# Hybrid attention and DeltaNet block: input projection by token blocks, convolution read from PSUM, low parts of the weights on VectorE

## The chip, the cores and the metric

One Trainium2 chip, all 8 cores, one launch. Each core runs the same program on its own window of tokens and there is no exchange between cores. The metric is the device time of the slowest core in microseconds (us), here 1190.95 us as the median of 3 runs.

## The reference, cut to what matters

```python
h = rms_norm(x, norm_mix_g[l])            # x: 2048 tokens x 1024
proj = h @ w_in[l]
(qa, ka, va, qi, ki, wi, qb, kb, vb, zb, bb, ab) = jnp.split(proj, SPLIT_POINTS, axis=-1)
...
qkv = jax.nn.silu(causal_depthwise_conv(jnp.concatenate([q, k, v], axis=-1), conv_w))   # 4 taps
...
x = x + jnp.concatenate([o_a, o_b], axis=-1) @ w_out[l]
h = rms_norm(x, norm_ffn_g[l])
x = x + jnp.square(jax.nn.relu(h @ w_ff1[l])) @ w_ff2[l]
return rms_norm(x, norm_final_g)
```

`rms_norm` scales each token by 1/sqrt(mean square) and each channel by a gain. The change lies in the first two lines and in the convolution with its SiLU. `o_a` is attention over selected keys, `o_b` the gated DeltaNet; both read the projection.

## The kernel before, in words

`program` runs three functions one after the other: `norm_and_projection`, `deltanet_and_selection` and `attention_and_mlp`. Each ends when all its engines are done and its stores have landed. The first one writes the projection to a DRAM tensor, `projT`, in 27 chunks of 128 output channels, tokens along the free axis; only it is changed.

Each fp32 product is made of three matmuls over rounded parts: a value is a high part (a copy to fp32r, made by ScalarE) and a low part (value minus high part). For each of the 8 slices of 128 input channels (KC = 8) TensorE does high x high, high weight x low token, low weight x high token (lines 314 to 316). A chain of these 24 matmuls fills one PSUM bank for 128 output channels and up to 512 tokens. I call it a wide unit with 512 tokens and a narrow one with the 260 that a core needs of its own 256 tokens (4 more for the convolution's reach, HALO).

**Tokens first.** The window of 2048 tokens is taken in 8 blocks of 256 (XB). For each: ScalarE squares it (L219), VectorE adds the squares (L180, L181), TensorE sums over partitions with a matrix of ones (L296), ScalarE takes the root by Ln and Exp (L240, L243), VectorE multiplies by gain and root (L189), ScalarE rounds to the high part (L229), GpSimd subtracts for the low part (L166). Both parts of all 2048 tokens stay in SBUF (`xh`, `xl`). The chains of the first two chunks follow the blocks (`project(b - 3)`).

**Then chunks.** The outer loop runs over the chunks, the inner one over the 4 blocks of 512 tokens. Eleven chunks are made for all tokens (44 wide units), 16 for the own tokens (16 narrow units). Each weight chunk is loaded once, 27 loads of 512 KB (L124, SyncE's queue). ScalarE makes its high part (L225), GpSimd its low part (L160), three slots deep. ScalarE copies each PSUM bank to `stage` (L279). For a convolution chunk VectorE then runs four taps over the 2048 tokens of `stage` (L203, L205), ScalarE applies SiLU (L256) and issues the store to `projT` from its own queue (L258; L287 for the chunks without convolution).

The order of the work on each engine is written out by hand; between engines there are semaphores, and an engine that waits holds up all that is behind it in its own order. SyncE's queue also loads five small constants and writes zeros to two DRAM tensors (L138, L142) after the seventh weight load.

```python
for c in range(2, N):
    w_load(c)
    if c == 6:
        for n in "ident triu strict upper_far off16".split():
            sp.dma_start(early[n][:, :], a[n]).then_inc(early_in, 16)
```

## Time and profile before

| what | us |
|---|---|
| median of 3 runs (1190.2 to 1190.96) | 1190.95 |
| the profiled execution, whole | 1192.69 |
| its span on core 3, the slowest | 1190.6 |
| spans of the eight cores | 1176.7 to 1190.6 |
| `norm_and_projection` on core 3, to the first instruction of the next function | 370.06 |

The profile is of one execution, read on core 3. A row of busy time counts instructions, not waiting; matmul records overlap, so TensorE's pace is read from the distance of their starts. PEclk is the clock that TensorE was granted, 1.00 for the higher of its two levels (2.4 GHz), 0.50 for the lower (1.2 GHz).

### The profile page before, as it was taken

How to read it: one execution, taken by the hardware profiler on the slowest of the kernel's cores; microseconds unless marked ns; L12 is line 12 of the kernel's file. 1: busy time of each engine (PE TensorE's matmuls, PEld its weight loads, DVE VectorE, ACT ScalarE, POOL GpSimd, SP SyncE). 2: the span in 40 equal slices, each digit the busy share in tenths (PEclk: the TensorE clock that was granted, in tenths of full speed). 3: DMA queues.
4: the chain of work that ended last, by engine and by line, in shares of the span. 5: the costliest groups of instructions: out<-in, count | busy, mean ns of one | idle time of the engine just before them, and what ended most of it. 6: DMA issues, size and time to landing. Idle time of an engine off the chain costs nothing. (4 is left out here: it accounts for less than half of the span.)

```text
span 1190.6 us, 16351 instructions; the slowest of 8 cores (1176.7 to 1190.6 us)
## 1 busy us (share of the span) xinstructions
PE 929.7 (78%) x5861; PEld 808.1 (68%) x5861; DVE 715.2 (60%) x1145; ACT 571.4 (48%) x953; POOL 464.3 (39%) x617
## 2 busy tenths in 40 slices
PE   0368989999994236887776677774789898999997
PEld 0257878888884214766666577673567688999996
DVE  3873245433330456676999987786788735555543
ACT  3443132322221225566788888722576645445443
POOL 1544112223220348656688866511010033444440
PEclk9979999999997558998899999987899998999999
DMA  5232422333313982224687442200400053555551
GB/s 141 71 106 104 138 93 62 111 113 108 114 63 99 210 229 57 57 68 96 152 230 185 117 113 58 60 21 17 196 18 1 1 163 121 195 178 178 185 190 50
DMA packets 119167, 133.10 MB, mean 112 GB/s; under 512 B 31808, under 2 KB 98848, under 8 KB 116640
## 3 DMA queue, kind: packets, MB, share of 16 engines
q1 hardware_dynamic: 115200, 118.42, 35.0%
q10 hardware_dynamic: 3888, 13.63, 2.9%
q8 instruction: 48, 0.79, 0.3%
q14 instruction: 31, 0.25, 0.1%
HBM read 106.83 MB, written 25.20 MB: 111 GB/s over the span
## 5 line engine op out<-in xcount | busy, mean ns | idle before, releaser
L1333 POOL TENSOR_TENSOR m_wl<-m_raw,m_wh 128x1024 fp32r<-128x1024 f32 x38 | 91.7, 2414 | 247.3 <-ACT m_wh L1490 247.3
L314 PE MATMUL ps<-xh,wh 128*128 128x512 f32 (+1 forms) x480 | 177.7, 370 | 7.7 <-POOL wl L160 5.2
L315 PE MATMUL ps<-xl,wh 128*128 128x512 f32 (+1 forms) x480 | 175.7, 366 | 0.0
L316 PE MATMUL ps<-xh,wl 128*128 128x512 f32 (+1 forms) x480 | 175.5, 366 | 0.0
L160 POOL TENSOR_TENSOR wl<-wraw,wh 128x1024 fp32r<-128x1024 f32 x18 | 49.6, 2755 | 187.2 <-ACT wh L225 187.2
L314 PEld LDWEIGHTS ps<-xh,wh 128*128 128x128 f32 x480 | 92.1, 192 | 23.3 <-POOL wl L160 5.8
L203 DVE TENSOR_SCALAR work<-stage,cw 128x2048 f32<-128x2048 f32 (+1 forms) x12 | 15.3, 1271 | 150.4 <-ACT stage L279 141.4
L315 PEld LDWEIGHTS ps<-xl,wh 128*128 128x128 f32 x480 | 91.9, 191 | 14.5
L316 PEld LDWEIGHTS ps<-xh,wl 128*128 128x128 f32 x480 | 91.7, 191 | 14.5
L1430 PE MATMUL m_ps<-m_ah,m_wh 128*128 128x256 f32 x320 | 93.9, 293 | 3.8 <-DVE m_al L1669 2.9
L1431 PE MATMUL m_ps<-m_al,m_wh 128*128 128x256 f32 x320 | 91.7, 287 | 0.0
L1432 PE MATMUL m_ps<-m_ah,m_wl 128*128 128x256 f32 x320 | 91.7, 287 | 0.0
L1490 ACT ACTIVATE m_wh<-m_raw 128x1024 fp32r<-128x1024 f32 x72 | 75.8, 1053 | 33.0 <-DMA m_raw<-w_units 32.7
L279 ACT ACTIVATE stage<-ps 128x512 f32<-128x512 f32 (+1 forms) x60 | 31.4, 539 | 119.5 <-PE ps L316 113.6
L728 POOL TENSOR_TENSOR g_sol<-g_sol,g_prod 32x14 f32<-32x14 f32 (+6 forms) x224 | 75.4, 337 | 17.6
L205 DVE SCALAR_TENSOR_TENSOR work<-stage,cw,work 128x2048 f32<-128x2048 f32 (+1 forms) x36 | 78.3, 2175 | 1.3
L726 POOL TENSOR_TENSOR g_prod<-g_sys,g_sol 32x14 f32<-32x14 f32 (+6 forms) x224 | 71.9, 321 | 17.5
L1430 PE MATMUL m_ps<-m_th,m_wh 128*128 128x256 f32 x256 | 72.5, 283 | 1.1 <-DVE m_tl L1676 1.1
L1116 DVE TENSOR_SCALAR_CACHE_REDUCE g_junk<-g_vals,g_trial 128x2048 int8<-128x2048 f32 x31 | 72.5, 2338 | 0.1
L1431 PE MATMUL m_ps<-m_tl,m_wh 128*128 128x256 f32 x256 | 72.4, 283 | 0.0
L1432 PE MATMUL m_ps<-m_th,m_wl 128*128 128x256 f32 x256 | 72.4, 283 | 0.0
L1430 PEld LDWEIGHTS m_ps<-m_ah,m_wh 128*128 128x128 f32 x320 | 62.4, 195 | 5.7 <-issue 2.9
(248 smaller groups left out, 2446.6 us busy)
## 6 DMA issues: line engine op xcount, KB each, us to landing
m_raw<-w_units SPq DMA_DIRECT2D x72, 512.0 KB, 4.1
wraw<-w_proj SPq DMA_DIRECT2D x18, 512.0 KB, 3.7
work<-xT SPq DMA_DIRECT2D x8, 1024.0 KB, 8.1
projT<-work ACTq DMA_DIRECT2D x8, 1024.0 KB, 4.1
g_kv<-projT SPq DMA_DIRECT2D x32, 256.0 KB, 5.4
g_rot<-projT SPq DMA_DIRECT2D x41, 128.0 KB, 6.3
g_rot<-projT SPq DMA_DIRECT2D x20, 256.0 KB, 6.2
work<-w_proj SPq DMA_DIRECT2D x9, 512.0 KB, 4.0
```

Of the source, the lines that this page charges most:

```text
L205: ins = nc.vector.scalar_tensor_tensor(out=conv_acc[:, n % 2, 0:w], in0=stage[:, u, first + j:first + j + w], scalar=cw[:, k, j:j + 1], in ...
L314: nc.tensor.matmul(acc, high[:, kc, :], part(xh, kc), start=(kc == 0), stop=False)
L315: nc.tensor.matmul(acc, high[:, kc, :], part(xl, kc), start=False, stop=False)
L316: last = nc.tensor.matmul(acc, low[:, kc, :], part(xh, kc), start=False, stop=(kc == KC - 1))
L726: st.do(nc.gpsimd.tensor_tensor(part, n[:, j + 1:, j:j + 1].to_broadcast(shape), sol[:, j:j + 1, 0:j].to_broadcast(shape), ALU.mult))
L728: ins = nc.gpsimd.tensor_tensor(sol[:, j + 1:, 0:j], sol[:, j + 1:, 0:j], part, ALU.subtract)
L1116: pick.do(nc.vector.tensor_scalar(low, s, own(trial).bitcast(fp32), None, ALU.is_ge, ALU.add, accum_out=own(count)))
L1333: engine.tensor_tensor(wl[:, n % RING, :], raw[:, n % RAW, :], wh[:, n % RING, :].bitcast(fp32), ALU.subtract).then_inc(done, 1)
L1430: nc.tensor.matmul(dst, hi, x_hi, start=first, stop=False)
L1431: nc.tensor.matmul(dst, hi, x_lo, start=False, stop=False)
L1432: return nc.tensor.matmul(dst, lo, x_hi, start=False, stop=last)
L1490: nc.scalar.activation(wh[:, n % RING, :], raw[:, n % RAW, :], ACT.Copy).then_inc(w_hi, 1)
```

## The change

The outer loop now runs over blocks of 512 tokens, in two passes (`TokenPlan`). Pass 1 takes 4 blocks, the own one first: the indexer chunk, keys and values, 3 wide units for each block, and 4 narrow units (indexer queries) for the first. Its tokens are multiplied by the gain only; the root is applied to the result, when VectorE reads the bank (`evacuate`). Pass 2 takes the 4 blocks again, in order: 8 wide convolution units each, and for the last block 12 narrow units between them. There the tokens are loaded again and multiplied by gain and root (`scale`, the root spread into a PSUM bank). This makes 60 units, as before: 44 wide, 16 narrow.

Tokens no longer stay in SBUF: `x_raw` holds one block in 4 groups of 128 x 1024, `xh` and `xl` hold 12 slices of 512 (XR) for 8 in use. Weights are loaded once for each pass and block that uses them: 54 loads in place of 27, and 8 blocks of tokens of 2 MB in place of 8 of 1 MB. A convolution unit is read from PSUM: ScalarE makes the first tap (`first_tap`) and saves the last 3 columns in `tails`, VectorE adds three taps from the bank and, at the block's edge, three of 1 to 3 columns from `tails` (`taps`), ScalarE applies SiLU. All stores are issued by SyncE.

Every engine counts units in slots: slot s is about the time in which TensorE works on unit s. In slot s, VectorE evacuates or adds the taps of unit s-1 and makes the low part of the weight for unit s+2 (`splits_at`); `by_pool` gives False for each weight, so VectorE makes all 54 low parts. GpSimd makes the low parts of the tokens from the second block on, VectorE those of the first. The tokens of a block are prepared in the last two slots of the block before, two groups in each (`groups_at`), ahead of the taps in VectorE's order. The constants and zeros stand in SyncE's slot 20.

The diff, cut to its core (the removed lines are those printed above):

```diff
--- before.py
+++ after.py
@@ -48,284 +48,428 @@
...
+class TokenPlan:
...
+        conv = lambda first: [("conv", C_CONV + k, k) for k in range(first, first + B_HEADS)]
+        plain = lambda first, n: [("plain", first + k, 0) for k in range(n)]
+        indexer = plain(C_SMALL, 1)
+        keys_values = plain(C_KA, 1) + plain(C_VA, 1)
+        own_first = plain(C_QI, 4)
+        own_last = [x for three in zip(plain(C_QA, 4), conv(0), [("z", C_Z + k, 0) for k in range(4)]) for x in three]
+        self.NB = NB
+        self.blocks = [NB - 1] + list(range(NB - 1)) + list(range(NB))
+        self.loads, self.units = [], []
+        for kind in indexer + own_first + keys_values:
+            self.units.append((len(self.loads), 0, NB - 1, kind in own_first))
+            self.loads.append(kind)
+        again = len(self.loads)
+        self.loads += indexer + keys_values
+        for i in range(1, NB):
+            self.units += [(again + k, i, self.blocks[i], False) for k in range(3)]
+        for i in range(NB, 2 * NB):
+            long = conv(B_HEADS) + conv(2 * B_HEADS)
+            short = own_last if i == 2 * NB - 1 else []
+            for k, kind in enumerate(long):
+                for what in [kind] + short[3 * k // 2:3 * (k + 1) // 2]:
+                    self.units.append((len(self.loads), i, self.blocks[i], what in own_last))
+                    self.loads.append(what)
...
+    def splits_at(self, s):
+        return [n for n, first in enumerate(self.first_use) if max(first - 2, 0) == s]
+    def groups_at(self, s):
+        out = [(0, g) for g in range(4)] if s == 0 else []
+        for i in range(1, len(self.blocks)):
+            end = self.x_last[i - 1]
+            out += [(i, g) for g, at in enumerate((end - 1, end - 1, end, end)) if at == s]
+        return out
...
+    XR, WR, RAW, SR, CR, BANKS = 12, 4, 3, 4, 3, 5
...
+        by_pool = lambda n: False
+        lo_count = lambda n: sum(by_pool(i) == by_pool(n) for i in range(n + 1))
...
+        def x_low(eng, i, g):
+            engine, done = (nc.vector, xl_dve) if i == 0 else (nc.gpsimd, xl_pool)
+            eng.wait_ge(xh_done, 4 * i + g + 1)
+            at = x_slot(i, 2 * g)
+            engine.tensor_tensor(xl[:, at:at + 2], x_raw[:, g], xh[:, at:at + 2].bitcast(fp32), ALU.subtract).then_inc(done, 1)
...
+            def x_load(i, g):
+                if i:
+                    wait_x_low(sp, i - 1, g)
+                sp.dma_start(x_raw[:, g], xT[:, 2 * g:2 * g + 2, cols(i)]).then_inc(x_in[g], 16)
+            def w_load(n):
+                if n >= RAW:
+                    wait_low(sp, n - RAW)
+                sp.dma_start(w_raw[:, n % RAW], w_proj[plan.loads[n][1]]).then_inc(w_in[n % RAW], 16)
...
+            def store(u):
+                chunk, w, at = plan.loads[plan.units[u][0]][1], out_w(u), 512 * plan.units[u][2] + 512 - out_w(u)
+                to = projT[chunk, :, at:at + w]
+                if plan.kind[u] == "conv":
+                    n = plan.conv_at[u]
+                    sp.wait_ge(silu_done, n + 1)
+                    sp.dma_start(to, conv_out[:, n % CR, 0:w]).then_inc(conv_stored[n % CR], 16)
+                    return
...
+            for s in range(N + 3):
+                while n < len(plan.loads) and plan.first_use[n] - 4 <= s:
+                    w_load(n)
+                    n += 1
+                for i in range(1, NX):
+                    if s == plan.x_first[i - 1]:
+                        for g in range(4):
+                            x_load(i, g)
+                if s == 20:
+                    for name in "ident triu strict upper_far off16".split():
+                        sp.dma_start(early[name][:, :], a[name]).then_inc(early_in, 16)
                     sp.wait_ge(zeros_set, 1)
                     for u in range(2):
                         for to in blocks[1:3]:
                             sp.dma_start(whole(to[u]), zeros.rearrange("p (h c) -> p h c", h=B_HEADS)).then_inc(early_in, 16)
+                if 0 <= s - 3 < N:
+                    store(s - 3)
             sp.wait_ge(early_in, 16 * 9)
...
+            for s in range(N):
+                for i, g in plan.groups_at(s):
+                    if i:
+                        x_low(pool, i, g)
+                for n in plan.splits_at(s):
+                    if by_pool(n):
+                        split_low(pool, n)
...
+            def scale(i, g):
+                if i < NB:
+                    dve.wait_ge(sq_done, 4 * i + g + 1)
+                else:
+                    dve.wait_ge(x_in[g], 16 * (i + 1))
+                    dve.wait_ge(spread_done, i - NB + 1)
+                for k in (2 * g, 2 * g + 1):
+                    rows = x_raw[:, g, k % 2]
+                    if i < NB:
+                        nc.vector.tensor_scalar(rows, rows, gm[:, k:k + 1], None, ALU.mult).then_inc(scaled, 1)
+                    else:
+                        nc.vector.scalar_tensor_tensor(out=rows, in0=rows, scalar=gm[:, k:k + 1], in1=spread, op0=ALU.mult,
+                                                       op1=ALU.mult).then_inc(scaled, 1)
...
+            def taps(u):
+                n, k, w, acc = plan.conv_at[u], conv_k(u), out_w(u), acc_of(u)
+                halo, out, b = width(u) - w, conv_out[:, n % CR, 0:w], plan.units[u][2]
+                dve.wait_ge(const_in, 16)
+                dve.wait_ge(tap_done, n + 1)
+                for back in range(1, CONV):
+                    skip = 0 if halo else back
                     ins = nc.vector.scalar_tensor_tensor(
-                        out=conv_acc[:, n % 2, 0:w], in0=stage[:, u, first + j:first + j + w], scalar=cw[:, k, j:j + 1],
-                        in1=conv_acc[:, n % 2, 0:w], op0=ALU.mult, op1=ALU.add)
-                    if j < CONV - 1:
+                        out=out[:, skip:w], in0=acc[:, halo + skip - back:halo + w - back],
+                        scalar=cw[:, k, CONV - 1 - back:CONV - back], in1=out[:, skip:w], op0=ALU.mult, op1=ALU.add)
...
+                    dve.wait_ge(tail_done, last_tail)
+                tail = tails[:, b % 2, k]
+                for back in range(1, CONV):
+                    ins = nc.vector.scalar_tensor_tensor(out=out[:, 0:back], in0=tail[:, CONV - 1 - back:CONV - 1],
+                                                         scalar=cw[:, k, CONV - 1 - back:CONV - back], in1=out[:, 0:back],
+                                                         op0=ALU.mult, op1=ALU.add)
...
+            for s in range(N + 2):
+                if s - 1 in plan.by_dve_at:
+                    evacuate(s - 1)
+                for i, g in plan.groups_at(s):
+                    scale(i, g)
+                    if i < NB:
+                        add_squares(i, g)
+                    if i == 0:
+                        x_low(dve, i, g)
+                if s - 1 in plan.conv_at:
+                    taps(s - 1)
+                for n in plan.splits_at(s):
+                    if not by_pool(n):
+                        split_low(dve, n)
...
+            def square(i, g):
+                act.wait_ge(x_in[g], 16 * (i + 1))
+                if g == 0:
+                    if i:
+                        act.wait_ge(ss_done, i)
+                    to = sq_sum[:, :, :]
+                else:
+                    before = 3 * i + g - 2
+                    if before > 0:
+                        act.wait_ge(sq_added, before)
+                    to = sq[:, g % 2]
+                nc.scalar.activation(to, x_raw[:, g], ACT.Square).then_inc(sq_done, 1)
...
+            def x_high(i, g):
+                act.wait_ge(scaled, KC * i + 2 * g + 2)
+                for k in (2 * g, 2 * g + 1):
+                    if KC * i + k >= XR:
...
+            def split_high(n):
+                act.wait_ge(w_in[n % RAW], 16 * (n // RAW + 1))
+                if n >= WR:
+                    act.wait_ge(acc_done, plan.last_use[n - WR] + 1)
...
+            def first_tap(u):
+                n, k, w, acc = plan.conv_at[u], conv_k(u), out_w(u), acc_of(u)
...
+                act.wait_ge(const_in, 16)
+                if n >= CR:
+                    act.wait_ge(conv_stored[n % CR], 16 * (n // CR))
+                if u in plan.long_at:
+                    b = plan.units[u][2]
+                    nc.scalar.activation(tails[:, (b + 1) % 2, k], acc[:, 512 - (CONV - 1):512], ACT.Copy).then_inc(tail_done, 1)
+                nc.scalar.activation(conv_out[:, n % CR, 0:w], acc[:, width(u) - w:], ACT.Copy, scale=cw[:, k, CONV - 1:CONV]).then_inc(tap_done, 1)
...
+            def silu(u):
+                n = plan.conv_at[u]
+                act.wait_ge(conv_done, n + 1)
+                rows = conv_out[:, n % CR, 0:out_w(u)]
+                nc.scalar.activation(rows, rows, ACT.Silu).then_inc(silu_done, 1)
...
+            def spread_root(i):
+                act.wait_ge(scaled, KC * i)
+                act.wait_ge(rstd_done, NB)
+                nc.scalar.activation(spread, rstd[:, cols(i)], ACT.Copy).then_inc(spread_done, 1)
...
+            for s in range(N + 3):
+                if s - 1 in plan.conv_at:
+                    first_tap(s - 1)
+                if s - 1 in plan.by_act_at:
+                    evacuate(s - 1)
+                if s - 2 in plan.conv_at:
+                    silu(s - 2)
+                for i in range(NB):
+                    if s == plan.x_first[i] + 1:
...
+                    (i, first), (_, second) = groups
+                    if i < NB:
+                        square(i, first)
+                        square(i, second)
+                    elif first == 0:
+                        spread_root(i)
+                    x_high(i, first)
+                    x_high(i, second)
+                for n in plan.splits_at(s):
+                    if n:
+                        split_high(n)
         @block.tensor
...
+            def bank_free(u):
+                if u in plan.conv_at:
+                    pe.wait_ge(conv_done, plan.conv_at[u] + 1)
+                    if u in plan.long_at:
+                        pe.wait_ge(tail_done, plan.long_at[u] + 1)
...
+            def project(u):
+                n, i, b, is_own = plan.units[u]
+                wait_low(pe, n)
+                if u >= BANKS:
+                    bank_free(u - BANKS)
+                w = width(u)
+                acc, high, low = acc_of(u), wh[:, n % WR], wl[:, n % WR]
+                for k in range(KC):
+                    if u == plan.x_first[i] and k % 2 == 0:
+                        wait_x_low(pe, i, k // 2)
+                    part = lambda x: x[:, x_slot(i, k), 512 - w:512]
+                    nc.tensor.matmul(acc, high[:, k, :], part(xh), start=(k == 0), stop=False)
+                    nc.tensor.matmul(acc, high[:, k, :], part(xl), start=False, stop=False)
+                    last = nc.tensor.matmul(acc, low[:, k, :], part(xh), start=False, stop=(k == KC - 1))
+                    if u == plan.x_last[i] and k < XR - KC:
+                        last.then_inc(x_free, 1)
...
+            for u in range(N):
+                project(u)
+                for i in range(NB):
+                    if u == plan.x_first[i]:
+                        sum_squares(i)
```

## Rows read from the trace of the kernel before

**Rows 1.** Windows, core 3: busy us (records) of PE, PEld, DVE, ACT, POOL; PEclk, DMA share, GB/s.
```profile
5.00:15.00 10.00, 0.00 (x0) 0.00 (x0) 0.47 (x1) 1.91 (x1) 0.00 (x0) 1.00 0.97 231
107.00:367.00 260.00, 254.84 (x1295) 217.94 (x1296) 93.39 (x48) 73.71 (x97) 64.76 (x25) 0.99 0.31 108
118.00:124.00 6.00, 6.00 (x28) 4.99 (x27) 0.00 (x0) 2.05 (x3) 2.39 (x1) 1.00 0.88 311
1000.00:1160.00 160.00, 160.00 (x1335) 160.00 (x1335) 87.45 (x140) 77.95 (x110) 67.83 (x28) 1.00 0.57 185
```
**Rows 2.** Waits of TensorE, 17 to 107 us: us in total, times, longest.
```profile
PE ps L296 <- DVE work L181: 57.9, 7, 17.1
```
**Rows 3.** Timeline, ends of wide and narrow units by their evacuations, and of the function.
```profile
129.00 0.60 ACT L279 ACTIVATE stage<-ps 128x512 f32<-128x512 f32 x1 [4.78 <-PE ps L316]
134.44 0.60 ACT L279 ACTIVATE stage<-ps 128x512 f32<-128x512 f32 x1 [4.84 <-PE ps L316]
...
364.53 0.39 ACT L279 ACTIVATE stage<-ps 128x260 f32<-128x260 f32 x1 [2.31 <-PE ps L316]
...
367.38 0.39 ACT L279 ACTIVATE stage<-ps 128x260 f32<-128x260 f32 x1 [2.46 <-PE ps L316]
367.80 0.33 ACTq L287 DMA_DIRECT2D projT<-stage  x1
...
370.06 0.34 SPq L678 DMA_DIRECT2D g_rot<-projT  x1
```
**Rows 4.** Timeline of TensorE after a wait for a weight's low part.
```profile
170.59 0.50 PE L314 MATMUL ps<-xh,wh 128*128 128x512 f32 x1 [3.29 <-POOL wl L160]
...
172.09 0.63 PE L315 MATMUL ps<-xl,wh 128*128 128x512 f32 x1
172.51 0.63 PE L316 MATMUL ps<-xh,wl 128*128 128x512 f32 x1
```
**Rows 5.** DMA issues of the first 5 us: KB each, median us to landing.
```profile
work<-xT SPq DMA_DIRECT2D x2, 1024.0 KB, 12.7
wraw<-w_proj SPq DMA_DIRECT2D x1, 512.0 KB, 13.8
```
**Rows 6.** Groups by line and shape, 0 to 400 us: busy us, mean ns.
```profile
L225 ACT ACTIVATE wh<-wraw 128x1024 fp32r<-128x1024 f32 x18 | 19.1, 1059 | 8.4 <-ACT work L256 6.1 <-ACT stage L279 1.2 <-issue 1.1
L180 DVE TENSOR_TENSOR work<-work 128x1024 f32<-128x1024 f32 x8 | 9.8, 1220 | 15.0 <-ACT work L219 15.0
L203 DVE TENSOR_SCALAR work<-stage,cw 128x2048 f32<-128x2048 f32 x8 | 10.3, 1286 | 141.4 <-ACT stage L279 141.4
L160 POOL TENSOR_TENSOR wl<-work,wh 128x1024 fp32r<-128x1024 f32 x9 | 21.7, 2414 | 23.3 <-ACT wh L225 23.3
```
**Rows 7.** Single lines of VectorE: ns min/median/max, first and last start.
```profile
L1230 DVE SCALAR_TENSOR_TENSOR g_relu<-g_ps,g_gg,g_aq x2: 750/750/751, 798.4 to 820.2; 128x512 f32<-128x512 f32 x2
...
L1118 DVE SCALAR_TENSOR_TENSOR g_trial<-g_drop,g_trial x31: 159/160/2265, 574.5 to 777.1; 128x1 int32<-128x1 int32 x31
...
L205 DVE SCALAR_TENSOR_TENSOR work<-stage,cw,work x36: 483/2352/4374, 141.8 to 342.9; 128x2048 f32<-128x2048 f32 x24, 128x256 f32<-128x256 f32 x12
...
L1682 DVE TENSOR_TENSOR m_prob<-m_prob,m_ps x72: 406/421/422, 962.2 to 1179.0; 128x256 f32<-128x256 f32 x72
```
**Rows 8.** Timeline of GpSimd and VectorE side by side.
```profile
60.42 4.49 POOL L166 TENSOR_TENSOR xl<-stage,xh 128x2048 fp32r<-128x2048 f32 x1 [5.32 <-ACT xh L229]
60.57 4.62 DVE L181 TENSOR_TENSOR work<-work 128x256 f32<-128x256 f32 x1
```
**Rows 9.** DMA issues, 0 to 370 us: KB each, median us to landing.
```profile
wraw<-w_proj SPq DMA_DIRECT2D x18, 512.0 KB, 3.7
...
projT<-stage ACTq DMA_DIRECT2D x12, 128.0 KB, 3.6
```
**Rows 10.** Timeline of SyncE's queue, the first and the last of 9 issues.
```profile
117.98 0.59 SPq L138 DMA_DIRECT2D e_ident<-ident  x1
...
124.14 2.96 SPq L142 DMA_DIRECT2D y_dram<-zeros  x1
```

349 lines of the change are left out of this document (145 added, 204 removed).

## The prediction

> **What bounds the kernel now.** The cores' spans lie within 14 us, so one core speaks for all, and the change ends where `norm_and_projection` ends: at 370.06 us [rows 3]. I read that function in windows. From 107 to 367 us TensorE has 254.8 us of records in 260 at a clock of 0.99 [rows 1], and the wide units end 5.44 us apart, the narrow ones 2.85 [rows 3]: this stretch is TensorE's own work. All units together need 44 x 5.44 + 16 x 2.85 = 285.0 us. The function takes 370.1, and the other 85 us lie almost all ahead of 107 us, where TensorE waits 57.9 us for sums of squares [rows 2], because norm, gain and splitting stand ahead of every chain. The change goes for these 85 us. What it puts in their place is read from prices and from what waits for what.
>
> **The head.** The first unit needs four groups of tokens and one weight's low part. At the start, 1 MB of tokens lands after 12.7 us and 512 KB behind 2 MB after 13.8 [rows 5], at 231 GB/s [rows 1]. Now 512 KB of tokens come first, landing at about 10.5, the last group at about 17. VectorE's slot 0 holds, in order and four times, scale, add, low part: a low part or an addition over 1024 columns is 1.22 us [rows 6], a scaling of 512 about 0.45 (1.29 for 2048 [rows 6], with a fixed part). Followed through ScalarE's 1.06 us steps [rows 6], the group chains end at 27.5; only behind them stands the first weight's low part, 1.25. TensorE starts at 29. Its first eight or so matmuls come 0.42 apart in place of 0.23, as after an idle time before [rows 4]: 1.6 us. The four sums of squares, 512 wide, cost it about 0.7 each, 2.8 in all.
>
> **Pass 1.** A block is only 3 units, 16.3 us. ScalarE squares the next block only behind the root of this one, which waits for the sum after its first unit. From there to the point where TensorE wants the last group of tokens there are 12 us once the first square is out. In them VectorE and GpSimd work on operands that both lie in SBUF, and these exclude each other: an addition of 0.42 us took 4.62 while GpSimd's subtraction of 4.49 ran [rows 8, 7]. Four subtractions of 2.41 [rows 6], eight scalings and the additions (3 x 1.22 + 0.7) come to 17 us. So each of blocks 2 and 3 costs 4.6 us, the first 3.8 as its additions start earlier: 13.0. The other price, 0, would hold if the two engines took turns at no cost; the row excludes it.
>
> **Pass 2, between blocks.** A wide unit gives VectorE three taps from PSUM at 0.75 (the nearest row, 512 columns from PSUM [rows 7]), three tiny ones at 0.16 [rows 7] and a low part of 1.22; with 0.03 for each step 4.2 us. With ScalarE's first tap ahead of it, some 0.85, the low part for unit u+2 is ready 5.05 us after unit u-1 ended. A unit lasts 5.44: it fits, by 0.4. Inputs from PSUM are not held up by GpSimd: 72 such additions took at most 422 ns while GpSimd was 42% busy [rows 7, 1]. At a block's end the slot doesn't fit. Count from the end of the sixth unit. The spread root is there at 2.1, then VectorE scales two groups (4 x 0.7) to 4.9, adds taps to 7.3, waits with the tiny taps for GpSimd's second subtraction to 9.5 and has the next weight's low part at 11.3, when the next block should have begun at 10.9. The two other groups are scaled by 14.0, their high parts made by 15.1, their low parts at 16.2 and 18.6; TensorE wants them at 13.6 and 16.3, and starts the block's second unit at 20.4 instead of 16.3. That is 4.1 us; 3.4 at the entry from pass 1, and 2.5 to 3.3 more where VectorE is still late from before: 3.4, 7.4, 6.6 and 6.6, together 24.0. Bounds: 0, if the slack of two weights hid it all, and 40, if every lateness added up.
>
> **SyncE's queue.** It now issues everything: 54 weights, 8 blocks, 60 stores. At the first slot of a block it waits for the second weight's low part (20.4 by the count above), then issues 2 MB of tokens, and only then the store of a unit whose buffer (three of them) the first tap of the new block needs. Before, the stores left on ScalarE's queue. A 128 KB store lands after 3.6 us [rows 9]; loads issued behind 2 MB took 13.8, against 3.7 alone [rows 5, 9]. I take the second price: 2.6 MB at about 300 GB/s, between 231 and 311 [rows 1], and 2 more put the store at 32, the first tap at 33, the low part for the fourth unit at 37.3, and TensorE wants it at 31.3. That is 6 us, at two blocks (the first has free buffers, the last loads nothing): 12.0; lower bound 0. The trace has no store behind a load on one queue, so this is the least certain term. The Trainium skill (DMA: Bandwidth & Descriptors, Queues, rings and completion order) says that SyncE and ScalarE each have their own rings, taken in ring order, and that the DMA engines alternate between the rows; by it the moved stores wait as I say, and that no run here shows yet. The constants in slot 20, which cost SyncE 9.1 us [rows 10] and nobody anything, now delay a store and with it a tap: 2.7 us.
>
> **Clock.** After idle times of some 3 us TensorE may come back at its lower level [rows 4]. Nine gaps of 2 to 6 us, five of them at 1.6: 8.0; bounds 0 and 20.
>
> **Hidden.** ScalarE has 3.1 us of work in 5.44. Twice the weights make 193 GB/s in pass 2, where 185 over 160 us took 57% of the DMA time [rows 1]. VectorE's 54 low parts are 67 us beside TensorE; if GpSimd made them they would stand against VectorE's tiny taps instead. The last block has narrow units between wide ones and slack everywhere. The tail: before, 2.8 us from the last unit to the next function; now a SiLU and two stores more in line, 3.7.
>
> **Sum.** 29.0 + 285.0 + 2.8 + 1.6 + 13.0 + 24.0 + 12.0 + 2.7 + 8.0 + 3.7 = 381.8 us against 370.1: 11.7 us longer. The rest of the kernel is unchanged. The profiled execution took 1192.7 us as a whole, 2.1 beyond its span and 1.7 over the median, so it would become 1204.4, and the median 1202.6. The 85 us are spent as: 29 of start, 60 of stalls at block edges.
>
> **The rivals.**
> - *The edges are mostly covered (faster).* The mechanism is the lead of two weights between VectorE and TensorE. If scalings and low parts at an edge take 3 us less than I count, or GpSimd's subtractions slip in while VectorE reads PSUM, its lateness stays under the lead. Then a third of the 60 us of stalls is left: about 40 us less than the forecast, 1163. For it: in five of eight units VectorE is at 4.2 of 5.44, and it catches up. Against it: pass 1 has no lead to give, its 13 us are shared-access time. It decides from where the low part of a block's first weight is ready within 10.9 us. Chance 0.33.
> - *VectorE bounds all of pass 2 (slower still).* The margin is 0.4 us a unit. If each of its eight steps took 0.1 more, 24 wide units at about 6.1 would add 16, the edges grow, and 1224 results. Against it: the 0.75 and 0.16 rows are steady. Chance 0.15.
> - *The stores don't wait.* If stores pass the loads on the same queue, 12 us and two cold starts (3) go: 1187.6 to 1190, no or little difference. The same skill page (Rules for kernel authors) holds that spreading DMAs over queues saves only issue time; by that rule the move itself is free, and no run here shows it. Chance 0.14.
> - *The change does little because TensorE doesn't start early:* excluded, since the first unit waits for nothing that ends later than 30 us.
>
> **Numbers.** The forecast has 0.38, the rivals 0.33, 0.15 and 0.14. A measurement of this kernel tells about 0.2%, 2.4 us, from no change. Slower by over that: 0.38 x 0.9 + 0.15 + 0.14 x 0.2 = 0.52; within: 0.03 + 0.14 x 0.3 + a little of the first rival = 0.09; faster: 0.39. The likeliest case alone is 1190 to 1216. The range over the cases is 1160 to 1226: its low end leaves out the half of the first rival in which nearly all stalls vanish, but for what 29 us of start and 285 of work force; its upper end takes half of the second.
>
> **What would show it.** Right: TensorE's first matmul of a unit near 29 us; in pass 1 gaps of 3 to 5 us in the first unit of each block, released by GpSimd's low part of the tokens; in pass 2 gaps at each first unit released by a VectorE low part and GpSimd, and at the fourth unit by VectorE's low part, with ScalarE's first tap waiting for a DMA of `projT`; wide units 5.44 apart elsewhere. Wrong: wide units evenly over 5.6 apart (VectorE bounds), no DMA wait at the first tap (stores pass), or the function ending before 350 us.

## The result, and the profile after

The changed kernel takes 1211.24 us as the median of 4 runs (1208.12 to 1216.06), against 1190.95: ratio 1.0176, 95% interval 1.0128 to 1.0224. It is slower, by 1.3 to 2.2%. Executions in which all cores of a die had a lower clock than the others are left out of the medians, here and below. The profiled execution took 1213.49 us as a whole, its slowest core (7) spans 1211.7. The same function is read below on core 3 (span 1198.8), as before; core 7 differs from it by TensorE's clock, told further down.

The function ends, by the first instruction of the next one, at 374.3 to 389.6 us on the eight cores, median 381.9, where it was 362.4 to 370.1, median 365.4: 16.5 us longer. The rest of the kernel takes 817 to 819 us in both (medians). TensorE's first rows and, by ScalarE's reads, the ends of two undisturbed wide units, core 3 timeline of the kernel after:

```profile
24.41 0.77 PE L460 MATMUL ps<-xh,wh 128*128 128x512 f32 x1 [24.41 <-DVE wl L156]
24.98 0.63 PE L461 MATMUL ps<-xl,wh 128*128 128x512 f32 x1
```

```profile
142.13 0.17 ACT L368 ACTIVATE tails<-ps 128x3 f32<-128x3 f32 x1 [1.95 <-PE ps L462]
...
147.73 0.17 ACT L368 ACTIVATE tails<-ps 128x3 f32<-128x3 f32 x1 [3.38 <-PE ps L462]
```

The wait of 57.9 us [rows 2] is gone and TensorE starts at 24.4, but ScalarE's first taps, which follow each unit's end, are 5.60 us apart where undisturbed units were 5.44 apart [rows 3]. Waits, core 3, 0 to 385 us of the kernel after (total, times, longest):

```profile
ACT tails L368 <- DMA projT<-conv_out: 71.3, 16, 13.3
DVE conv_out L290 <- ACT conv_out L369: 59.0, 21, 10.5
PE ps L460 <- DVE wl L156: 46.1, 9, 24.4
```

The first tap waits 16 times for a store to free its buffer, up to 13.3 us; VectorE's taps wait for the first tap, and TensorE for the low part that stands behind the taps. Of TensorE's 46.1 us, 24.4 are the start and 7.4 this one, core 3 timeline:

```profile
196.73 0.17 ACT L368 ACTIVATE tails<-ps 128x3 f32<-128x3 f32 x1 [13.31 <-DMA projT<-conv_out]
```

```profile
183.34 1.96 SPq L177 DMA_DIRECT2D x_raw<-xT  x4
185.35 0.92 SPq L190 DMA_DIRECT2D projT<-conv_out  x1
187.09 0.34 SPq L182 DMA_DIRECT2D w_raw<-w_proj  x1
187.48 1.83 SPq L190 DMA_DIRECT2D projT<-conv_out  x1
```

```profile
201.86 0.79 PE L460 MATMUL ps<-xh,wh 128*128 128x512 f32 x1 [7.41 <-DVE wl L156]
202.45 0.63 PE L461 MATMUL ps<-xl,wh 128*128 128x512 f32 x1
202.88 0.63 PE L462 MATMUL ps<-xh,wl 128*128 128x512 f32 x1
```

DMA issues of 182 to 190 us (KB each, median us to landing):

```profile
x_raw<-xT SPq DMA_DIRECT2D x4, 512.0 KB, 9.0
w_raw<-w_proj SPq DMA_DIRECT2D x2, 512.0 KB, 7.1
projT<-conv_out SPq DMA_DIRECT2D x2, 256.0 KB, 11.2
```

SyncE issues the next block's 2 MB, and behind them two stores of 256 KB that take 11.2 us to land, against 3.6 for 128 KB before [rows 9]. The first of them lands at 196.63, and the tap that needs its buffer starts at 196.73.

In pass 1 the edge looks like this, the tokens of the fourth block on core 3, GpSimd and VectorE side by side, and the wait of TensorE in that block's first unit:

```profile
94.28 5.72 POOL L168 TENSOR_TENSOR xl<-x_raw,xh 128x1024 fp32r<-128x1024 f32 x2 [8.58 <-ACT xh L352]
101.45 2.60 POOL L168 TENSOR_TENSOR xl<-x_raw,xh 128x1024 fp32r<-128x1024 f32 x1 [1.45 <-ACT xh L352]
105.51 2.89 POOL L168 TENSOR_TENSOR xl<-x_raw,xh 128x1024 fp32r<-128x1024 f32 x1 [1.45 <-ACT xh L352]
```

```profile
96.13 4.15 DVE L259 TENSOR_SCALAR x_raw<-x_raw,gm 128x512 f32<-128x512 f32 x2
100.20 1.21 DVE L269 TENSOR_TENSOR sq_sum<-sq_sum,sq 128x1024 f32<-128x1024 f32 x1
101.34 3.00 DVE L259 TENSOR_SCALAR x_raw<-x_raw,gm 128x512 f32<-128x512 f32 x2
```

```profile
108.45 0.50 PE L460 MATMUL ps<-xh,wh 128*128 128x512 f32 x1 [2.68 <-POOL xl L168]
```

Two scalings need 0.88 us where GpSimd rests. Here they take 4.15 and end at 100.28, 0.28 after GpSimd's subtractions (94.28 + 5.72 = 100.00), and the next two 3.00, until 104.34 (101.45 + 2.60 = 104.05). The two engines go by turns: scaling, high part (ScalarE), subtraction, next scaling.

Where TensorE's time went and came from, as medians over the eight cores from the starts of its matmuls (idle ahead of the units named, us):

| | predicted | measured |
|---|---|---|
| first matmul | 29.0 | 24.8 |
| edges of pass 1 (units 7, 10, 13) | 13.0 | 4.5 + 3.6 + 5.0 = 13.1 |
| edges of pass 2 (units 16, 24, 32, 40) | 24.0 | 1.4 + 4.9 + 3.9 + 4.0 = 14.2 |
| of these the constants | 2.7, beside them | some 2 |
| fourth units (27 and 35) | 12.0 | 7.5 + 7.0 = 14.5 |
| cold matmuls, the first ones with them | 9.6 | 13.6 |
| pace of the units | 0 | 44 x 0.16 + 16 x 0.03 = 7.5 |

With the 285.0 of the units and the 2.8 of the sums of squares, as predicted, the measured column adds up to 375.5 at the last matmul, which started at 377.5; the 2 us left are shorter gaps. From the last matmul to the end of the function it took 4.4 us, where the forecast had 3.7 behind the last unit.

### The profile page after: what moved, and what is told of

The parts are those of the page before. It is cut to its first block and busy times, and to the rows that moved or that the text cites. A ratio compares the mean times of both kernels' runs of the same rounds, so it can differ in the third digit from the quotient of the medians.

```text
span 1211.7 us, 16851 instructions; the slowest of 8 cores (1186.6 to 1211.7 us)
## 1 busy us (share of the span) xinstructions
PE 960.0 (79%) x5853; PEld 826.8 (68%) x5853; DVE 806.6 (67%) x1367; ACT 615.6 (51%) x1048; POOL 430.5 (36%) x610
## 5 line engine op out<-in xcount | busy, mean ns | idle before, releaser
L460 PE MATMUL ps<-xh,wh 128*128 128x512 f32 (+1 forms) x480 | 191.5, 399 | 55.6 <-DVE wl L156 43.3
L462 PE MATMUL ps<-xh,wl 128*128 128x512 f32 (+1 forms) x480 | 186.3, 388 | 0.0
L461 PE MATMUL ps<-xl,wh 128*128 128x512 f32 (+1 forms) x480 | 186.3, 388 | 0.0
L460 PEld LDWEIGHTS ps<-xh,wh 128*128 128x128 f32 x480 | 99.7, 208 | 81.3 <-issue 26.2
L168 POOL TENSOR_TENSOR xl<-x_raw,xh 128x1024 fp32r<-128x1024 f32 x28 | 74.2, 2665 | 225.0 <-ACT xh L352 225.0
L290 DVE SCALAR_TENSOR_TENSOR conv_out<-ps,cw,conv_out 128x511 f32<-128x511 f32 (+3 forms) x108 | 77.6, 719 | 70.2 <-ACT conv_out L369 67.6
L461 PEld LDWEIGHTS ps<-xl,wh 128*128 128x128 f32 x480 | 99.8, 208 | 16.7 <-issue 1.3
L462 PEld LDWEIGHTS ps<-xh,wl 128*128 128x128 f32 x480 | 99.3, 207 | 16.7
L870 POOL TENSOR_TENSOR g_prod<-g_sys,g_sol 32x14 f32<-32x14 f32 (+6 forms) x224 | 74.4, 332 | 17.6
L156 DVE TENSOR_TENSOR wl<-w_raw,wh 128x1024 fp32r<-128x1024 f32 x54 | 70.3, 1304 | 11.7 <-ACT wh L358 11.7
L1575 PEld LDWEIGHTS m_ps<-m_al,m_wh 128*128 128x128 f32 x320 | 62.6, 196 | 0.2
```

The costliest lines, as they stand in the source:

```text
L168: engine.tensor_tensor(xl[:, at:at + 2], x_raw[:, g], xh[:, at:at + 2].bitcast(fp32), ALU.subtract).then_inc(done, 1)
L290: ins = nc.vector.scalar_tensor_tensor(out=out[:, skip:w], in0=acc[:, halo + skip - back:halo + w - back], scalar=cw[:, k, CONV - 1 - back ...
L460: nc.tensor.matmul(acc, high[:, k, :], part(xh), start=(k == 0), stop=False)
L461: nc.tensor.matmul(acc, high[:, k, :], part(xl), start=False, stop=False)
L462: last = nc.tensor.matmul(acc, low[:, k, :], part(xh), start=False, stop=(k == KC - 1))
L870: st.do(nc.gpsimd.tensor_tensor(part, n[:, j + 1:, j:j + 1].to_broadcast(shape), sol[:, j:j + 1, 0:j].to_broadcast(shape), ALU.mult))
```

## The experiments

Each time is a median, each ratio is against the kernel before in the same session. "End" is the last matmul of the projection, the median of eight cores: 362.2 before, 377.5 in the changed kernel.

**1. Six convolution buffers.**

```diff
-    XR, WR, RAW, SR, CR, BANKS = 12, 4, 3, 4, 3, 5
+    XR, WR, RAW, SR, CR, BANKS = 12, 4, 3, 4, 6, 5
```

> Six output buffers for the convolution in place of three, nothing else. Theory (a store issued behind 2 MB of tokens frees the first tap's buffer late): the idle time ahead of the fourth unit of the second and third block of pass 2 (7.5 us each on core 7) goes, ScalarE's 70 us of waiting for a DMA of projT goes, and the function ends 12 to 18 us earlier (median over the cores 381.9 now, 364 to 370 then); the whole is 1193 to 1200. Rival (VectorE bounds pass 2, the waits for stores only fill its slack): ScalarE's wait goes but the gaps stay in another place, less than 4 us won.

1187.94 us, ratio 0.9943 (0.9916 to 0.9969); end 349.6. The waits of the first tap for a store are gone, core 3:

```profile
ACT tails L368 <- PE ps L462: 64.2, 22, 4.3
...
DVE conv_out L290 <- ACT conv_out L369: 28.2, 15, 3.0
```

Idle ahead of units 27 and 35 is 0 on all cores, the edges of pass 2 fall from 14.2 to 11.4, cold matmuls from 13.6 to 7.4: with the 14.5 us ahead of the fourth units 23.5 of the 27.9 us by which the end moves. That is more than the 12 to 18 us expected, and the time is 5 us under the expected range. One number made the change slower; with six buffers it is faster than before, by 0.3 to 0.8%.

**2. Convolution stores issued by ScalarE**, three buffers.

```diff
-                    sp.wait_ge(silu_done, n + 1)
-                    sp.dma_start(to, conv_out[:, n % CR, 0:w]).then_inc(conv_stored[n % CR], 16)
...
                 nc.scalar.activation(rows, rows, ACT.Silu).then_inc(silu_done, 1)
+                act.wait_ge(silu_done, n + 1)
+                act.dma_start(projT[chunk, :, at:at + w], rows).then_inc(conv_stored[n % CR], 16)
```

> The convolution's stores issued by ScalarE right behind its SiLU, as in the kernel before, three buffers kept. Theory (the store stands behind the loads on SyncE's queue, in SyncE's order and in the rings): both gaps go as with six buffers, 12 to 18 us won, less some 2 for ScalarE's issuing. Rival (only the DMA engines' share counts, whichever queue issues): the stores land as late as now beside 2 MB of tokens, and no more than half of the two gaps goes, 4 to 7 us won.

1187.84 us, ratio 0.9934 (0.9913 to 0.9954); end 352.4; idle ahead of units 27 and 35 is 0 again. At the block's edge, issues of 174 to 186 us, core 3:

```profile
x_raw<-xT SPq DMA_DIRECT2D x4, 512.0 KB, 8.3
w_raw<-w_proj SPq DMA_DIRECT2D x2, 512.0 KB, 9.0
projT<-conv_out ACTq DMA_DIRECT2D x2, 256.0 KB, 7.4
```

The 7.4 is the middle of two unlike stores. Issues and landings of each, core 3, windows 177 to 178.5 and 181.5 to 183 us:

```profile
178.02 0.33 ACTq L383 DMA_DIRECT2D projT<-conv_out  x1
...
179.25 1.98 SPq L177 DMA_DIRECT2D x_raw<-xT  x4
...
182.15 0.33 ACTq L383 DMA_DIRECT2D projT<-conv_out  x1
```

```profile
projT<-conv_out ACTq DMA_DIRECT2D x1, 256.0 KB, 3.5
...
projT<-conv_out ACTq DMA_DIRECT2D x1, 256.0 KB, 11.3
```

The first store now leaves ahead of the tokens and lands in 3.5 us. The second leaves behind them and takes 11.3, on a queue of its own, as long as on SyncE's queue. It is so on all cores: at this edge 3.5 to 4.6 us for the first store and 10.4 to 13.3 for the second; at the next edge 3.5 to 5.1 and 7.4 to 11.2. So the rival was right on the landing, and the theory on SyncE's order: what cost was that SyncE issued the first store 2.0 us or more behind the start of the token loads, and ScalarE issues it 1.2 us ahead. First taps wait 5.8 us in all for stores on core 3 (4.9 to 13.1 on the cores), in place of 71.3. The Trainium skill (DMA: Bandwidth & Descriptors, Rules for kernel authors) holds that spreading DMAs over queues doesn't help bandwidth and saves issue time alone; the landing times agree with that. The time it saves is small, but here it decided which transfer came first, and with the cold restarts and the edges that followed from it the end moved by 25 us. The rings of SyncE and ScalarE (section Queues, rings and completion order), which the prediction gave as the reason for the wait, shielded no store here.

**3. Tokens moved by 32 bytes in SBUF**, 8 floats of padding ahead of `xh` and behind `xl`.

```diff
+        sb("shift", [P, 8])
         xh, xl = sb("xh", [P, XR, 512], f32r), sb("xl", [P, XR, 512], f32r)
+        sb("back", [P, 8])
```

> The token buffers xh and xl lie 32 bytes further in each partition, all behind them 64. Wide units take 5.60 us now and took 5.44 before, every matmul 0.233 in place of 0.227. Theory (the moving operand's place in SBUF): 5.44 again with the shift, the function 7 us shorter. Rival (anything else, such as the weights' place or the engines' traffic): 5.60 as now.

1212.76 us, ratio 1.0154 (1.0119 to 1.0190). Units stay at 5.60: moving the tokens by 32 bytes and the weights by 64 doesn't give the old pace back.

**4. All low parts of the weights by GpSimd.**

```diff
-        by_pool = lambda n: False
+        by_pool = lambda n: True
```

> All 54 low parts of weights by GpSimd in place of VectorE. Theory (edges and stores cost, VectorE's slot has slack in between): TensorE starts 1 to 8 us earlier, each edge of pass 2 is 1 to 2 us shorter, the two gaps behind the stores stay; the function ends 5 to 12 us earlier. Rival (VectorE's load is the bound): 20 us or more earlier. Third (GpSimd and VectorE's tiny taps exclude each other): no gain or slower.

1219.28 us, ratio 1.0221 (1.0171 to 1.0270). The first matmul comes at 13.3, but the end is at 385.5. VectorE's tiny tap, 0.62 us in the changed kernel, takes two and a half times that, by line and shape, 0 to 380 us, core 3:

```profile
L304 DVE SCALAR_TENSOR_TENSOR conv_out<-tails,cw,conv_out 128x1 f32<-128x1 f32 x31 | 49.0, 1581 | 1.1
```

In the changed kernel most of the tiny taps take 0.22 us, and six of 96 on core 3 take 2.3 to 2.4. They are not the whole loss. On core 3 a gap of 7.6 us stands ahead of unit 5, where there was none: the weight's load, in SyncE's order behind the next tokens, was awaited until 43.3.

```profile
43.30 1.06 ACT L358 ACTIVATE wh<-w_raw 128x1024 fp32r<-128x1024 f32 x1 [11.71 <-DMA w_raw<-w_proj]
```

The shares of the two weren't measured apart. In this order of work VectorE is the better place, except perhaps for the very first weight.

**5. Six buffers, and tokens loaded and prepared earlier**, with rings of 16 slices, 8 raw groups and two sums.

```diff
-            out += [(i, g) for g, at in enumerate((end - 1, end - 1, end, end)) if at == s]
+            when = (end - 2, end - 2, end - 1, end - 1) if i <= self.NB else (end - 4, end - 3, end - 2, end - 1)
+            out += [(i, g) for g, at in enumerate(when) if at == s]
...
-    XR, WR, RAW, SR, CR, BANKS = 12, 4, 3, 4, 3, 5
+    XR, WR, RAW, SR, CR, BANKS = 16, 4, 3, 4, 6, 5
-        x_raw, sq = sb("x_raw", [P, 4, 2, 512]), sb("sq", [P, 2, 2, 512])
-        sq_sum = sb("sq_sum", [P, 2, 512])
+        x_raw, sq = sb("x_raw", [P, 8, 2, 512]), sb("sq", [P, 2, 2, 512])
+        sq_sum = sb("sq_sum", [P, 2, 2, 512])
...
-                    if s == plan.x_first[i - 1]:
+                    if s == (plan.x_first[i - 2] + 1 if 1 < i <= NB + 1 else plan.x_first[i - 1]):
...
```

> Six convolution buffers as before in this series (that kernel: 1187.9 us, last matmul of the projection at 349.6 us, TensorE idle 22 to 27 us inside the projection, 5 to 10 us of cold matmuls), and now each block's tokens are scaled and split earlier: rings of 16 token slices, of 8 raw groups and of two sums; in pass 1 one slot earlier, in pass 2 one group a slot over four slots. Nothing is left out. Theory A (what is left of the stalls is work of VectorE, ScalarE and GpSimd that stands too late at each block's edge, and fits if it is spread): idle falls under 8 us, the cold matmuls to some 2, last matmul at about 326, time about 1164. Theory B (there is no room: GpSimd's and VectorE's shared access and VectorE's near full slots only move the stalls): last matmul within 5 us of 349, time 1183 to 1190. Theory C (VectorE bounds pass 2 now that loads don't hide it): idle moves into the blocks, wait for DVE wl above 15 us, time 1175 or more.

1174.45 us, ratio 0.9876 (0.9824 to 0.9928); end 334.8. The stalls at the edges were lateness, not lack of room: of the third block on, none costs over 0.5 us. The end missed 326, above all because 6 to 10 us of idle time came up ahead of units 5 to 7, whose weights now landed behind 4 MB of tokens.

**6. The same, the first low part by GpSimd.**

```diff
-        by_pool = lambda n: False
+        by_pool = lambda n: n == 0
...
+            split_low(pool, 0)
             for s in range(N):
```

> The kernel of e5_early with the low part of the first weight made by GpSimd alone, ahead of all else, and all others by VectorE. Where GpSimd made all low parts, the first matmul came at 13 us in place of 25, but the first unit then waited for token groups (gaps 0.6, 1.5, 2.3) and for the second weight. Theory A: the second unit starts at about 27 in place of 31, and everything after it is 4 to 6 us earlier: about 1159. Rival: GpSimd's 4.5 us hold VectorE's first scalings and low parts up (shared access), the token groups come later by as much, and the gain is under 1.5 us against e5_early.

1172.83 us, ratio 0.9819 (0.9763 to 0.9875); end 334.2. The second unit starts 6.4 us earlier (26.1 for 32.5), but units 5 to 7 wait for the same weights, and the end moves by 0.6. Against experiment 5 the time is undecided.

**7. Constants and zeros in slot 45.**

```diff
-                if s == 20:
+                if s == 45:
```

> The changed kernel with the constants and zeros issued in SyncE's slot 45 instead of 20. Prediction's term: 2.7 us for the constants. Theory A (they delay a store in front of the first tap of block 2 of pass 2, three convolution buffers): the gap ahead of the fourth block's first unit (unit 24), 3.1 to 3.4 us, falls to 1 to 2, time 1208 to 1210. Rival (the gap at unit 24 is the entry from pass 1 alone): the gap stays over 3 us, and the time stays within 1 us of the changed kernel's 1211.

1207.95 us, ratio 1.0134 (1.0089 to 1.0180), which overlaps the changed kernel's interval. The trace decides: idle time at units 23 to 26 falls from 4.9 to 2.8 us (medians), the gap ahead of unit 24 itself from 3.2 to none on core 3, where at unit 50 a gap of 3.3 comes up instead (median over the cores 1.8), so moving the constants takes away the cost in one place and brings some of it back in another.

**8. Operands of the matmuls at the addresses of the kernel before**, the weights 8192 bytes below theirs (193952 for 202144), as four buffers of each part take more room than three. Only the order of the buffers and padding are changed.

```diff
+        stage, conv_out = sb("stage", [P, SR, 512]), sb("conv_out", [P, CR, 512])
+        sb("gap0", [P, 520])
+        xh = sb("xh", [P, XR, 512], f32r)
...
+        sb("gap1", [P, 1024])
+        xl = sb("xl", [P, XR, 512], f32r)
...
+        sb("gap2", [P, 13240])
         wh, wl = sb("wh", [P, WR, KC, P], f32r), sb("wl", [P, WR, KC, P], f32r)
```

> The changed kernel with its buffers placed in SBUF as before: both parts of the tokens at the very addresses that they had (64 KB apart), the weights at the addresses of the kernel before. Only the placement is changed. In the changed kernel every 512-wide matmul starts 0.2333 us after the last, in the kernel before 0.2267; shifting the tokens by 32 bytes left the mean. Theory A (the operands' place in SBUF sets it): pitch back to 0.227, a wide unit 5.44 instead of 5.60, some 7 us less, about 1204. Rival (it comes from the way the ring or the chains are written, or from nothing in SBUF): pitch stays 0.2333 and the time within 3 us of the changed kernel's.

1211.77 us, ratio 1.0177 (1.0135 to 1.0220): no gain in time where 7 us were expected, but the pace is the old one. TensorE in an undisturbed unit, core 3, the changed kernel and then this one:

```profile
140.53 0.40 PE L460 MATMUL ps<-xh,wh 128*128 128x512 f32 x1
140.76 0.40 PE L461 MATMUL ps<-xl,wh 128*128 128x512 f32 x1
140.99 0.40 PE L462 MATMUL ps<-xh,wl 128*128 128x512 f32 x1
141.23 0.40 PE L460 MATMUL ps<-xh,wh 128*128 128x512 f32 x1
```

```profile
140.98 0.39 PE L464 MATMUL ps<-xh,wh 128*128 128x512 f32 x1
141.21 0.39 PE L465 MATMUL ps<-xl,wh 128*128 128x512 f32 x1
141.44 0.39 PE L466 MATMUL ps<-xh,wl 128*128 128x512 f32 x1
141.66 0.39 PE L464 MATMUL ps<-xh,wh 128*128 128x512 f32 x1
```

A unit is 24 such steps: 5.60 and 5.44 us. With three buffers TensorE waits for stores and VectorE; its idle time grew from 45 to 47 us and the end came only 3.7 us earlier.

**9. Together: 5, 6 and the placement, five raw weight buffers filled at once, the third block's tokens loaded in slot 6.**

```diff
+    XR, WR, RAW, SR, CR, BANKS = 16, 4, 5, 4, 6, 5
...
+            for k in range(1, RAW):
+                w_load(k)
...
+                    if s == (6 if i == 2 else plan.x_first[i - 2] + 1 if 1 < i <= NB + 1 else plan.x_first[i - 1]):
...
```

> All that the runs so far bear out, in one kernel: six convolution buffers, tokens prepared earlier, the first low part on GpSimd, the operands of the matmuls at the places of the kernel before, and five raw weight buffers, the first five weights loaded at once, the tokens of the third block later, behind the weights of units 5 and 6. In e5_early and e6_early_head TensorE was idle 3 to 6 us ahead of each of units 5 to 7, until weights behind token loads had come. Theory A (those waits were the weights' place in SyncE's queue, and placement is worth 0.16 us a wide unit): TensorE idle ahead of units 5 to 7 under 3 us in all, wide units 5.44, last matmul at 312 to 318 against 334 to 335, time about 1150. Rival 1 (the token groups of the second block then come too late, by the same queue): the idle time moves to units 7 and 8, last matmul at 325. Rival 2 (the clock takes back what is gained): the function ends as in theory A and the rest is longer by more than 5 us.

1160.94 us, ratio 0.9737 (0.9704 to 0.9770); end 320.6. This is faster than both kernels, but 11 us over the 1150 expected, with the end 3 us beyond 312 to 318. From unit 1 on one gap over 1 us is left, ahead of unit 7, 5.2 us on every core; some 4 us more are waits for token groups inside the first unit, which now starts at 13.6. VectorE, core 3:

```profile
46.57 3.00 DVE L262 TENSOR_SCALAR x_raw<-x_raw,gm 128x512 f32<-128x512 f32 x2
...
51.65 3.08 DVE L161 TENSOR_TENSOR wl<-w_raw,wh 128x1024 fp32r<-128x1024 f32 x1 [0.21 <-ACT wh L361]
```

It is the shared access again: two scalings of 0.88 take 3.00 and a low part of 1.22 takes 3.08 while GpSimd subtracts. The first rival had named the place, unit 7, but with SyncE's queue as the cause. What each edit is worth within this kernel wasn't measured.

**10. Only the tokens at their old addresses**, the weights right behind them (the padding ahead of `wh` is 8 floats).

> The changed kernel with the two parts of the tokens at the addresses of the kernel before (64 KB apart) and the weights right behind them, 55 KB below where they were before. With tokens and weights both at their old places the pitch was 0.2267 us. Theory A (the tokens' place, or the distance of their two parts, sets it): 0.2267. Theory B (the weights' place): 0.2333 stays.

1207.79 us in a single execution, so only the pace is read from it, core 3:

```profile
140.32 0.39 PE L464 MATMUL ps<-xh,wh 128*128 128x512 f32 x1
...
141.02 0.40 PE L464 MATMUL ps<-xh,wh 128*128 128x512 f32 x1
```

Three matmuls in 0.70 us are 0.2333 apart, where experiment 8 has 0.68. The tokens lie at their old place in both; it is the weights' place that decides.

**11. Low parts of the tokens in pass 1 by VectorE.**

```diff
-            engine, done = (nc.vector, xl_dve) if i == 0 else (nc.gpsimd, xl_pool)
+            engine, done = (nc.vector, xl_dve) if i < NB else (nc.gpsimd, xl_pool)
```

> The changed kernel with the tokens' low parts of pass 1 made by VectorE too, as those of the first block are; GpSimd makes those of pass 2 alone. Prediction's term: 13.0 us at the three edges of pass 1, as shared-access time of VectorE and GpSimd. In the changed kernel a scaling at such an edge waits up to 3 us for a subtraction of GpSimd, and each edge has gaps of 2.9 us ahead of the last group and about 2 more at the second unit. Theory A (the two engines' shared access makes the edge): VectorE's own 12 to 13 us of work per block fit the 16.8 us, the gaps at 64 to 70, 87 to 92 and 109 to 115 us fall under 0.6 each, TensorE is through pass 1 9 to 13 us earlier; time about 1199. Rival (VectorE has too much work at the edge whoever holds the access): gaps within 1 us of before, time within 3 us of the changed kernel's 1211.

1202.83 us, ratio 1.0065 (1.0031 to 1.0099); end 365.5. The edges of pass 1 fall from 13.1 to 4.7 us, and unit 16 starts 11.0 us earlier (112.8 for 123.8). VectorE has 12 subtractions more and is through sooner, since its scalings no longer wait, by line and shape, 0 to 380 us, core 3, the changed kernel and then this one:

```profile
L259 DVE TENSOR_SCALAR x_raw<-x_raw,gm 128x512 f32<-128x512 f32 x32 | 27.7, 911 | 9.2 <-DMA gm<-g_mix 8.7 <-ACT sq_sum L340 0.4
```

```profile
L168 DVE TENSOR_TENSOR xl<-x_raw,xh 128x1024 fp32r<-128x1024 f32 x16 | 19.6, 1224 | 6.4 <-ACT xh L352 6.4
...
L259 DVE TENSOR_SCALAR x_raw<-x_raw,gm 128x512 f32<-128x512 f32 x32 | 14.0, 480 | 9.2 <-DMA gm<-g_mix 8.8 <-ACT sq_sum L340 0.4
```

The theory had the gaps under 0.6 us each and 1199; 4.7 us of edges and 1202.83 came. The edit takes away two things at once, the shared access and GpSimd's slower subtraction (2.60 to 2.89 us for 1.22), so of the 8.4 us it wins it doesn't say how many are the waiting's; and experiment 5, which leaves the subtractions to GpSimd but prepares the tokens a slot earlier, has no gap over 0.5 us at units 10 to 15 either. The edges are shared access and lateness together.

A scaling has one SBUF tensor as input, and yet it waited. The Trainium skill (SBUF — State Buffer, Who interferes with whom) says that such an operation can enter a mode in which VectorE takes the pair of ports that it shares with GpSimd, and that the loser is blocked for a whole instruction. The traces agree: 0.91 us on average and 2.62 at most beside GpSimd, 0.48 on average and 0.49 at most without it.

**12. Experiment 9 with the weights low in SBUF**, `wh` at 71072 bytes in place of 193952, moved by a multiple of 4096.

```diff
         xh = sb("xh", [P, XR, 512], f32r)
+        sb("gap1", [P, 704])
+        wh, wl = sb("wh", [P, WR, KC, P], f32r), sb("wl", [P, WR, KC, P], f32r)
+        xl = sb("xl", [P, XR, 512], f32r)
...
```

> The kernel e9_best with the weights' two parts moved down in SBUF, from 193952 and 210336 bytes of a partition to 71072 and 87456, that is by a multiple of 4096, with the high part of the tokens left in place and the low part 2816 bytes up. In e9_best, e8_place and the kernel before (weights from 193952 up) the pitch is 0.2267 us, in the changed kernel (118432) and e10_x_place (138976, token parts in their old places) 0.2333. Theory A (the region decides: high addresses for the weights): 0.2333, last matmul 327 against 320.6, time about 1168. Theory B (their offset within 4096 bytes, 1440 in all three fast ones, decides): 0.2267 stays, time within 3 us of e9_best's 1161.

1158.72 us, ratio 0.9728 (0.9679 to 0.9777), within 3 us of experiment 9, and the pace is 0.2267, core 3:

```profile
140.08 0.39 PE L462 MATMUL ps<-xh,wh 128*128 128x512 f32 x1
...
140.76 0.39 PE L462 MATMUL ps<-xh,wh 128*128 128x512 f32 x1
```

The region isn't what decides: theory A fell. (Its text puts the weights of the kernel before at 193952; they lay at 202144, also 1440 bytes past a multiple of 4096.)

## Why the prediction came out as it did

- **The start** was put 4.2 us too late. The count of VectorE's slot 0 was right in kind: the first weight's low part was the last thing awaited, and came out at 24.4.
- **Pass 1's edges**: 13.0 predicted, 13.1 measured. That VectorE and GpSimd hold each other up there is shown by the rows and by experiment 11, its share in the 13.1 isn't. The prediction had the additions waiting; it was above all the scalings, and the additions took their plain 1.21. The close number has luck in it: the prices named add up to 17.6, not 17, and how 4.6 a block follows from them and the 12 us isn't written out.
- **Pass 2's edges** were oversized, 24.0 against 14.2. The count carried each lateness into the next edge. VectorE caught up further than that: in experiment 1, with the stores out of the way, the entry costs 1.8 and each edge between blocks 2.8 to 4.0. The tiny taps went the other way: priced at 0.16 each, most took 0.22 and some 2.3, so that one of one column came to 0.62 on average.
- **Stores behind loads**: the order of issue, the place (units 27 and 35) and the size (12.0 against 14.5) held. The reason given for the slow landing, one queue taken in order, isn't borne out: issued behind the loads, a store took 11.3 us on ScalarE's queue too. Taking the wait away was worth more than the term, 27.9 us of end, since it also gave back cold restarts and part of the edges. The rival in which stores don't wait is refuted by the first taps' waits of up to 13.3 us. That experiments 1 and 2 measure its price, 1187.6 to 1190, is luck: it took 12 to 15 us off a forecast that was 8.7 too low.
- **The constants** cost some 2 us in place of 2.7.
- **Cold matmuls** were undersized, 9.6 against 13.6: gaps over 1.7 us were nine on six of the cores, as counted, but the matmuls behind shorter gaps came slower too.
- **The pace of a unit** is a step that failed, a cost put at nothing: "all units together need 285.0 us" took 5.44 over from the kernel before. They took 5.60, and 7.5 us in all, because the buffers lie elsewhere in SBUF. It stayed hidden in the sum because edges and start were counted too high by 14 us. By the prediction's own sign, units over 5.6 apart would have meant that VectorE bounds pass 2; the cause was another.
- **The clock.** Cores 6 and 7, and they alone, were granted 0.85 from 107 to 367 us (0.99 in [rows 1]). Windows of core 7, with the columns of [rows 1]:

```profile
230.00:290.00 60.00, 52.17 (x190) 42.08 (x189) 40.65 (x65) 22.63 (x37) 8.59 (x5) 0.78 0.48 140
290.00:380.00 90.00, 88.70 (x461) 77.78 (x460) 60.44 (x90) 37.80 (x62) 6.53 (x3) 0.83 0.54 146
```

  Core 3 has 0.94 and 1.00 there. They end at 388.1 and 389.6, 7 to 9 us behind the others' median of 380.8. Another of the four executions of this kernel has the two cores at 0.89 over the whole span, where they have 0.90 here, and it is the slowest (1216.06); in the other two executions cores 1 and 2 are the slowest, and they took 1208.12 and 1208.99. One execution of the kernel before has the two cores at 0.90 as well (1205.79, in the session of experiments 9 to 11), so it isn't the change alone; what brings it on stays open.
- **The rivals.** That edges are mostly covered was wrong for this kernel: 41.8 us of edges and waits for stores are left, where that rival had 20. But experiments 1 and 5 turn the kernel into just that: VectorE does have the room. VectorE doesn't bound pass 2: undisturbed units follow each other at TensorE's own pace. The sum, 381.8, met the measured end of the function, 381.9 as the median of the cores, by errors of opposite sign; core 3, for which it was made, ended at 379.9. Nor is the difference right: the forecast of 11.7 us longer starts from core 3, which ended last before (370.1), while the median of the cores moved by 16.5. Those 4.8 us, and in two of the four executions the clock of cores 6 and 7, are why the median of the time came out 8.7 us over the forecast; the two undisturbed executions are 5.5 and 6.4 over.

## What to carry to other kernels

When one engine issues stores and loads, count for each store what it issues ahead of it, and give the store's buffer that much depth, or have another engine issue it; here three buffers more, or the other engine, were worth 23 us by the medians (28 by the ratios) and changed the sign of the result. Before an engine is called full, look whether its work is late or too much: moved earlier, the same work fitted. A helper engine that takes work over can cost more than it saves, where both want the same access.

## What the runs showed of the hardware that was not expected

- Matmuls of 512 columns start 0.2267 or 0.2333 us apart, and the weights' address decides, with the tokens' high part in one place (experiments 8, 9, 10 and 12). The addresses, in bytes of a partition, are added up from the sizes of the buffers in the kernels' order. Fast were weights from 193952 and from 71072 bytes, and 202144 in the kernel before; slow those from 118432, 118496, 138976 and 155296. The fast ones lie 1440 bytes past a multiple of 4096, the slow ones 3744 or 3808. What rule stands behind that stays open; other offsets weren't tried.
- A store of 256 KB landed after 3.5 to 5.1 us when issued just ahead of 2 MB of loads; issued behind them it took 7.4 to 13.3 on ScalarE's queue and 8.7 to 11.5 on SyncE's, which issued the loads (experiment 2 and the changed kernel, all cores).
- VectorE's scaling of a tensor in SBUF waits for GpSimd's subtraction: 2.62 us at most for an instruction of 0.48. Its tap of one column goes from 0.62 to 1.58 us on average when GpSimd makes the weights' low parts.
